# Second half of the retention output product in split fp32r form in place of raw fp32 form

## The edit

The products of outputs 4 to 7 go from `d_form` to `t_form`. For that y gets a high and a low part (`y_parts`, ScalarE and VectorE, head by head), `w_o` chunks 8 to 15 are split like other weights, and the residual of these outputs adds both halves of the bank. The order of the chunks and the plan of the split slots move: three up chunks in place of six come between the output weights and the first hidden weights, and four up chunks in place of six are split during the residuals.

```diff
 def direct(chunk):
-    return chunk[0] in ("w_o", "ple_w0", "gate0", "ple_w1", "swa_kv", "swa_o", "gate1") or (chunk[0] == "up0" and chunk[1] < FIRST)
+    name, c = chunk
+    return (name in ("ple_w0", "gate0", "ple_w1", "swa_kv", "swa_o", "gate1") or (name == "up0" and c < FIRST)
+            or (name == "w_o" and c < 2 * FIRST_O))
...
-    for i, chunk in enumerate(outs):
-        plan.append(chunk)
-        n = i - (2 * KT - 1 - 2 * (early - 1))
-        if n >= 0 and n % 2 == 0:
-            plan.append(("up0", FIRST + n // 2))
-    plan += [("up0", m) for m in range(FIRST)]
-    plan += [("ple_w0", c) for c in range(2)]
+    plan += outs
+    plan += [("up0", FIRST + m) for m in range(early // 2)] + [("up0", m) for m in range(FIRST)]
+    plan += [("ple_w0", c) for c in range(2)] + [("up0", FIRST + m) for m in range(early // 2, early)]
...
-    [V_FIRST - KT + 2, V_FIRST - KT + 3, V_FIRST + 2] + [UP_FIRST + W_SLOTS + i for i in range(3)], W_SLOTS)}
+    [V_FIRST - KT + 2, V_FIRST - KT + 3, V_FIRST + 2] + [UP_FIRST + i for i in range(3)], W_SLOTS)}
+O_LAST = NTH["w_o", 2 * KT - 1]
...
-W_PLACE = slot_plan(len(WEIGHTS), W_SLOTS, dict.fromkeys(W_SINCE, 1), dict.fromkeys(W_BORROWED, V_LAST - W_SLOTS - 2),
+W_PLACE = slot_plan(len(WEIGHTS), W_SLOTS, dict.fromkeys(W_SINCE, 1), dict.fromkeys(W_BORROWED, O_LAST - W_SLOTS - 2),
...
+        y_parts = wide("y_parts", 3 * D, [P, RET_HEADS * DV_T, 2, WIN], F32R)
...
+        def outputs_ahead(m):
+
+            if m < FIRST_O:
+                return NTH["w_o", 2 * FIRST_O] + W_SLOTS + 2
+            return min(AHEAD[NTH["w_o", 2 * m + 1]], UP_FIRST + min(m - FIRST_O, 3))
...
             for m in range(FIRST_O, KT):
-                d_form([("o", m)], 2, lambda k: y[:, k, :])
+                t_form([("o", m)], 2, lambda k: y_parts[:, k],
+                       ready=(lambda k: pe.wait_ge(y_lo, k // DV_T + 1)) if m == FIRST_O else None)
...
+            def head_hi(h):
+
+                if h < RET_HEADS - 1:
+                    act.wait_ge(y_done, h + 1)
+                else:
+                    act.wait_ge(y_done_last, DV_T)
+                part = slice(h * DV_T, (h + 1) * DV_T)
+                act.activation(y_parts[:, part, 0, :], y[:, part, :], ACT.Copy).then_inc(y_hi, 1)
...
             head_moments_of(3)
+            head_hi(2)
+            split(NTH["w_o", 2 * FIRST_O] + 1)
+            head_hi(3)
...
-            for m in range(1, KT):
-                squared(0, m - 1)
-                split(UP_FIRST + min(m, W_SLOTS + 3) - 1)
+            for m in range(KT):
+                if m > 0:
+                    squared(0, m - 1)
+                split(outputs_ahead(m))
...
+            def head_lo(h):
+
+                dv.wait_ge(y_hi, h + 1)
+                part = slice(h * DV_T, (h + 1) * DV_T)
+                dv.tensor_tensor(y_parts[:, part, 1, :], y[:, part, :], y_parts[:, part, 0, :].bitcast(F32),
+                                 ALU.subtract).then_inc(y_lo, 1)
...
+            head_lo(2)
+            split(NTH["w_o", 2 * FIRST_O] + 1)
+            head_lo(3)
...
-                first = xp[:, m, :] if n == 0 else summed[:, m % 2, :]
+                halved = n == 1 or m >= FIRST_O
+                first = summed[:, m % 2, :] if halved else xp[:, m, :]
                 chain(dv.scalar_tensor_tensor(out=first, in0=xres[:, m, :], scalar=ALPHA, in1=ps[:, b, 0:WIN],
                                               op0=ALU.mult, op1=ALU.add))
-                if n == 1:
+                if halved:
                     chain(dv.tensor_tensor(xp[:, m, :], first, ps[:, b, WIN:2 * WIN], ALU.add))
...
-                residual(0, ("o", m), m, UP_FIRST + min(m, W_SLOTS + 3) - 1)
+                residual(0, ("o", m), m, outputs_ahead(m))
```

More of the change, by code:

```diff
@@ L269 @@
 W_BORROWED = range(W_SLOTS, W_SLOTS + 3)
-W_PLACE = slot_plan(len(WEIGHTS), W_SLOTS, dict.fromkeys(W_SINCE, 1), dict.fromkeys(W_BORROWED, V_LAST - W_SLOTS - 2),
+W_PLACE = slot_plan(len(WEIGHTS), W_SLOTS, dict.fromkeys(W_SINCE, 1), dict.fromkeys(W_BORROWED, O_LAST - W_SLOTS - 2),
                     dict(zip(W_SINCE, W_GATES)))
-assert max(n for n, (s, _) in enumerate(W_PLACE) if s in W_BORROWED) <= V_LAST
+assert max(n for n, (s, _) in enumerate(W_PLACE) if s in W_BORROWED) <= O_LAST
 OUT_SINCE = CHUNKS.index(("w_o", 0))
@@ L455, in build @@
         y_done, y_done_last = sem("y_done"), sem("y_done_last")
+        y_hi, y_lo = sem("y_hi"), sem("y_lo")
         xp_done, xp_sq = sem("xp_done"), sem("xp_sq")
@@ L1301, in _ @@
                     value(h, m)
+                    if h == 2 and m < 2:
+                        head_hi(m)
                     if (h, m) == (3, 1):
@@ L1761, in _ @@
                     value(h, m)
+                    if h == 2 and m < 2:
+                        head_lo(m)
                     if (h, m) == (3, 1):
```

## What the kernel has to compute

```python
def retention_mixer(x, w_in, gn_g, w_out):
    proj = (x @ w_in).astype(jnp.float32)
    q, k, v, g = jnp.split(proj, [D_MODEL, 2 * D_MODEL, 4 * D_MODEL], axis=-1)
    ...
    o = (o_intra + o_cross.transpose(1, 0, 2, 3, 4)).reshape(B, S, RET_HEADS, RET_DV)
    y = jax.nn.silu(g) * head_layer_norm(o, gn_g)      # (1, 1024, 2048)
    return y.astype(x.dtype) @ w_out                   # (2048, 1024)

def reference(...):
    ...
        x = layer_norm(alpha * x + h, ln_mix_g[i], ln_mix_b[i])
        x = layer_norm(alpha * x + sq_relu_mlp(x, mlp_w1[i], mlp_w2[i]), ln_ffn_g[i], ln_ffn_b[i])
```

## Baseline

| what | value |
|---|---|
| time, median of 3 runs | 668.23 us (666.34 to 668.52) |
| profiled execution, slowest core's span | 666.7 us (cores 664.2 to 666.9) |
| TensorE products busy | 654.5 us, 98% |
| VectorE busy | 444.6 us, 67% |
| ScalarE busy | 325.9 us, 49% |
| share of the chain that ended last: TensorE / VectorE / DMA | 86% / 4% / 4% |
| DMA over the span | 143.19 MB, 215 GB/s |

### Profiler output for the unedited kernel

How to read it: one execution, slowest core, us unless ns; L and a number is a source line. 1 busy time by engine, 2 the same in 40 slices (tenths; PEclk the granted TensorE clock), 3 DMA queues, 4 the chain that set the end, 5 groups by cost and what they waited for, 6 DMA issues and landing times.

```text
span 666.7 us, 10111 instructions; the slowest of 8 cores (664.2 to 666.9 us)
## 1 busy us (share of the span) xinstructions
PE 654.5 (98%) x3826; PEld 594.6 (89%) x3826; DVE 444.6 (67%) x684; ACT 325.9 (49%) x522; POOL 60.5 (9%) x76
## 2 busy tenths in 40 slices
PE   7999999999999999999999999999999999999998
PEld 5888888999999999999999999999999657888864
DVE  4664442587627786645678888576277867989882
ACT  4422221276525654304267666545146557687742
POOL 0075462400001000000200000000000000000000
PEclk9999999999999999999999999999999999999999
DMA  7945436288833856678985676977397978799992
GB/s 233 320 128 155 108 114 111 59 233 236 231 95 91 252 160 172 191 207 253 301 291 165 186 221 216 260 225 227 103 307 245 326 245 262 251 321 339 323 322 106
DMA packets 40640, 143.19 MB, mean 215 GB/s; under 512 B 4816, under 2 KB 5888, under 8 KB 40592
## 3 DMA queue, kind: packets, MB, share of 16 engines
q1 hardware_dynamic: 38304, 135.55, 65.7%
q0 software_dynamic: 2288, 7.00, 4.6%
HBM read 141.22 MB, written 1.31 MB: 214 GB/s over the span
## 4 chain that ended last, share of the span: by engine, by line
PE 86%; DVE 4%; DMA 4%; issue 2%; ACT 2%; POOL 1%; SPq 0%; DVEq 0%; ACTq 0%
PE ps L724 22%; PE ps L728 10%; PE ps L699 8%; PE ps L741 5%; PE ps L745 4%; PE ps L744 4%; PE ps L826 4%; PE ps L831 4%; PE ps L830 4%; PE ps L873 3%; PE ps L876 3%; PE ps L877 3%; PE ps L754 3%; DMA raw<-in_up 2%; PE ps L857 2%
## 5 line engine op out<-in xcount | busy, mean ns | idle before, releaser
L1562 DVE TENSOR_TENSOR wl<-raw,wh 128x1024 fp32r<-128x1024 f32 x112 | 138.8, 1250 | 35.5 <-ACT wh L1197 35.0
L1197 ACT ACTIVATE wh<-raw 128x1024 fp32r<-128x1024 f32 x112 | 117.8, 1056 | 88.6 <-PE ps L724 65.9
L724 PE MATMUL ps<-xw,wh 128*128 128x384 f32 x376 | 108.7, 361 | 0.3 <-DVE wl L1562 0.3
L728 PE MATMUL ps<-xw,wl 128*128 128x192 f32 x376 | 94.3, 251 | 0.0
L728 PEld LDWEIGHTS ps<-xw,wl 128*128 128x128 f32 x376 | 71.8, 191 | 0.2
L724 PEld LDWEIGHTS ps<-xw,wh 128*128 128x128 f32 x376 | 70.6, 188 | 0.7 <-issue 0.5
L724 PE MATMUL ps<-h,wh 128*128 128x384 f32 x216 | 62.4, 361 | 0.0
L728 PE MATMUL ps<-h,wl 128*128 128x192 f32 x216 | 54.5, 252 | 0.0
L826 PE MATMUL ps<-xs,wh 128*128 128x512 f32 x126 | 50.2, 398 | 2.6 <-DVE xs L1562 1.5
L830 PE MATMUL ps<-xs,wh 128*128 128x512 f32 x126 | 49.7, 394 | 0.0
L831 PE MATMUL ps<-xs,wl 128*128 128x512 f32 x126 | 49.7, 394 | 0.0
(11 more groups left out here) (344 smaller groups left out, 1492.3 us busy)
## 6 DMA issues: line engine op xcount, KB each, us to landing
raw<-in_down SPq DMA_DIRECT2D x44, 512.0 KB, 5.1
raw<-in_up SPq DMA_DIRECT2D x34, 512.0 KB, 8.2
raw<-in_w_g SPq DMA_DIRECT2D x16, 512.0 KB, 5.4
raw<-in_x_tok SPq DMA_DIRECT2D x16, 512.0 KB, 5.4
raw<-in_w_v SPq DMA_DIRECT2D x16, 512.0 KB, 4.7
raw_window<-in_down SPq DMA_DIRECT2D x11, 512.0 KB, 11.1
raw<-in_w_q SPq DMA_DIRECT2D x8, 512.0 KB, 8.5
raw<-in_gate SPq DMA_DIRECT2D x8, 512.0 KB, 9.0
```

Source lines behind the costliest of these rows:

```text
L724: first = pe.matmul(ps[:, b, 0:2 * WIN], wh[s][:, w], x, start=k == 0, stop=False)
L728: mm = pe.matmul(ps[:, b, WIN:2 * WIN], wl[s][:, w], x[:, 0], start=False, stop=k == chunks * KT - 1)
L1197: act.activation(wh[slot][:], raw[r][:], ACT.Copy).then_inc(raw_hi, 1)
L1562: dv.tensor_tensor(lo, src, hi.bitcast(F32), ALU.subtract).then_inc(raw_lo, 1)
```

## Timing with the edit

Slower: a run takes 1.5% more time than it did.

The changed kernel takes 677.29 us (median of 4 runs, 676.41 to 679.61) against 668.16 us before (666.34 to 668.52): a ratio of 1.0146, 95% interval 1.0118 to 1.0175. It is 9.1 us slower, where 666.0 us was forecast.

A forecast was written before the change was run, and what follows sets the result against it. TensorE was taken to set the time in the retention output stage, busy for 98% of the span. Sum: 668.2 - 2.4 + 0.2 = 666.0 us, predicted between 664.3 and 668.2.

The forecast's parts named there:

- 2.4 us less of TensorE products in outputs 4 to 7: Retention output stage: 64 products at 0.288 us in place of 0.326 us each take 2.4 us off TensorE's path.
- 0.2 us for small things: Final sum: 0.2 us added to the time, not itemised.
- the added splits fit into idle time: Between 282 and 325 us: eight weight splits, 10 us of VectorE, against some 19 us in which it is idle.
- The strongest way to the slower side: Up-projection: VectorE starts two chunks behind, TensorE waits 5 us in all, giving 670.8 us; slower by over 0.3%: 0.08.

The follow-up runs named there:

- the last variant: Third up chunk split during the norm as well, added to the variant with fewer splits ahead of the residuals; 665.67 to 667.49 us, ratio to before 0.9965.

## Review

### Why the prediction was wrong

The forecast was 666.0 us: 2.4 us less of TensorE products in outputs 4 to 7, all of it on the path, and 0.2 us for small things. Measured were 677.29 us.

- **What TensorE saves was right.** On core 3 the norm sums (the products that form the mean and variance behind the last output) start 5.95 us later although TensorE waits 8.35 us there: the difference, 2.40 us, is the saving. In a variant with the splits placed so that no long wait came, the spans were 661.8 to 663.6 us against 664.2 to 666.9.

- **The step that failed is that the added splits fit into idle time.** I set 10 us of added VectorE work against 19 us of its idle time between 282 and 325 us, with no term of the sum for it beyond the 0.2 us of small things. There was idle time; it was 13 us even after the change. But it is no room: splits and residuals of an output stand in one program order on two engines that hand to each other, in the kernel before 3.84 us a round. Its last four residuals (one for each output, 4 to 7) on core 3, the slowest core of the changed kernel, stood like this:

```profile
313.47 0.35 DVE L1797 SCALAR_TENSOR_TENSOR xp<-xres,ps 128x192 f32<-128x192 f32 x1
...
317.30 0.35 DVE L1797 SCALAR_TENSOR_TENSOR xp<-xres,ps 128x192 f32<-128x192 f32 x1
...
321.14 0.35 DVE L1797 SCALAR_TENSOR_TENSOR xp<-xres,ps 128x192 f32<-128x192 f32 x1
...
322.71 0.35 DVE L1797 SCALAR_TENSOR_TENSOR xp<-xres,ps 128x192 f32<-128x192 f32 x1
```

  The last output's products ended at 322.5 and the last residual started at 322.71: the chain was just level with TensorE, and no split stood ahead of this residual. The norm sums followed 1.72 us later. The change put six splits ahead of the first residual, three ahead of residual 5, one ahead of each of 4, 6 and 7, and one more VectorE addition into each of those rounds, while TensorE got 2.4 us faster. On the same core, whose last write of y started at 292.8 us against 292.9 before, they then stood like this:

```profile
311.81 0.35 DVE L1833 SCALAR_TENSOR_TENSOR summed<-xres,ps 128x192 f32<-128x192 f32 x1
...
318.31 0.35 DVE L1833 SCALAR_TENSOR_TENSOR summed<-xres,ps 128x192 f32<-128x192 f32 x1
...
322.54 0.35 DVE L1833 SCALAR_TENSOR_TENSOR summed<-xres,ps 128x192 f32<-128x192 f32 x1
...
329.37 0.35 DVE L1833 SCALAR_TENSOR_TENSOR summed<-xres,ps 128x192 f32<-128x192 f32 x1
```

  The first residual started 5.6 us later than before (304.23 in place of 298.60 us), but the first four then follow each other without a split between them, and residual 4 came 1.7 us sooner than before. Residuals 5 and 6 came 1.0 and 1.4 us later, and the last one 6.7: it stood 6.83 us behind residual 6, where that had been 1.57.

- **The main cause of the slower time** is this late last residual, for which TensorE stood still for 8.35 us, and in it the split of the fourth up chunk above all. With that one split taken from ahead of the last residual, TensorE's wait on core 3 fell from 8.35 to 3.4 us. Part of it is a load: the chunk goes into the raw slot that the third chunk leaves at 322.24 us, and ScalarE waits 2.4 us for it; with the chunk loaded earlier the last residual came 2.6 us sooner (core 0). The rest is the serial rounds. With one output chunk split ahead of each of residuals 3 to 5, one up chunk ahead of residual 6 and none ahead of residual 7, the wait at the norm was gone.

- **The second cause is the clock, which I had left out.** TensorE's pause of 8.35 us was followed by some 8 us of work at a granted clock of 0.50, which is 1.2 of 2.4 GHz, and the stretch behind the pause, from the norm sums to the embedding products, took 15.07 us, not 11.05. With products that nobody reads put into the pause, the clock stayed at 1.00 and the stretch was back at 11.05 us, though the norm sums came as late, within 2 us: 4.0 us are the clock's. The Trainium skill (TensorE: Matmul & The Clock Gate, "What's actually happening") says that the throttled 1.2 GHz is the state of an idle array and that activity releases it; these runs agree, by the 0.50 behind the pause and the 1.00 without it.

- **The strongest way to the slower side was misplaced.** I put it in the later up-projection, as 5 us of waits for low halves because only four chunks are split ahead. No such wait came: in the changed kernel the longest single wait behind the norm sums is 1.0 us, and it is not in the up-projection. The danger was not that too few chunks are split ahead of the hidden products but that so many are split ahead of the last residual. A wait there did come in the variant that split fewer ahead of the last residuals: 2.5 to 4.4 us at the fourth split hidden product, by the same raw slot, and it took 671.17 to 672.51 us.

- **The loads I had not followed.** I took the new order of chunks as harmless. Where a chunk's slot is freed by a split, the order of the loads decides which split the load waits for: here the fourth up chunk's waited for the third's. In the variant that split fewer, splitting the third up chunk during the norm as well, so that this load could start at 335 in place of 342 us, took out that wait, and the kernel then took 665.67 to 667.49 us.

So 8.35 us of wait and 4.02 us of slow clock, less 2.40 us saved, make 9.97 us on core 3; its span grew by 10.1 us, the other cores' by 7.2 to 9.6, and the median time by 9.1 us. What stays open is whether any order of the splits gives more than the 2 us of span that the last variant showed; the ratio of its time, 0.9965, has an interval that just reaches 1.

### What to carry to other kernels

Idle time of an engine is room only if the added work does not stand in program order ahead of something that the critical engine waits for. Before adding to such a queue, read off the chain's own round (start of one residual to the next) and how far it is ahead at the place where the critical engine joins it; here the rounds of 3.84 us ended just level with TensorE's products (322.71 against 322.5 us), so a split ahead of the last residual had to show. When chunks change order, look for each load whose slot a later-placed instruction frees. Price a new pause of TensorE with the work behind it at half clock; here that added 4.0 us to one of 8.35.

### What the runs showed of the hardware

- Shorter pauses of TensorE cost the clock as much: after waits of 3.4 us (fourth up chunk not split ahead of the last residual) and 3.5 us (the same splits in another order) the granted clock was 0.50 until about 333 us as well, and the stretch from the norm sums to the embedding products took 15.5 and 14.4 us on core 0 in place of 11.05.
- Filler products (128 columns, read by nobody) in the pause kept the clock at 1.00 while they ran and behind them; put behind the pause they were themselves slow, 11.49 us for what took 8.65 us in it.
